# Moving decay blocks ahead of squares and norms on ScalarE, and a row scaling behind a residual add on VectorE, in a hybrid decoder layer

**Profiler page.** The page is one execution under the profiler, slowest core; times in us unless marked ns, Lnnn a source line. Parts: engine busy times, 40 slices in busy tenths (PEclk is TensorE's granted clock), DMA queues, the critical chain, the costliest instruction groups (busy, mean ns, idle before and its releaser), DMA issues. The chain is left out here.

```text
span 1315.4 us, 30282 instructions; the slowest of 8 cores (1307.6 to 1315.4 us)
## 1 busy us (share of the span) xinstructions
PE 1097.6 (83%) x8103; PEld 648.7 (49%) x8103; DVE 901.1 (69%) x1710; ACT 846.3 (64%) x1866; POOL 455.1 (35%) x935
## 2 busy tenths in 40 slices
PE   0251578898998989899998588999999999999996
PEld 0221455665666666666665343444444444445542
DVE  0034568788788888888787543993797499448962
ACT  1032677777787877777787424885688388657741
POOL 6003234344444344335334303850453065103300
PEclk9985899899998999999899889999999999999999
DMA  8993211121121212212216944962300310030002
GB/s 132 146 166 87 66 42 42 50 74 49 58 75 50 74 70 70 74 41 66 70 60 107 190 114 122 158 106 81 113 1 17 114 63 1 34 120 34 2 28 97
DMA packets 55882, 100.66 MB, mean 77 GB/s; under 512 B 8257, under 2 KB 35833, under 8 KB 55604
## 3 DMA queue, kind: packets, MB, share of 16 engines
q0 software_dynamic: 20832, 30.07, 15.9%
q1 hardware_dynamic: 34788, 67.58, 15.5%
q10 hardware_dynamic: 96, 1.08, 0.3%
HBM read 104.09 MB, written 25.76 MB: 99 GB/s over the span
## 5 line engine op out<-in xcount | busy, mean ns | idle before, releaser
L2173 PE MATMUL ps<-hnA,WA 128*128 128x512 bf16 x1408 | 309.6, 380 | 4.9 <-DVE hnA L1938 2.5
L1931 DVE SCALAR_TENSOR_TENSOR A<-R,vecB,A 128x512 f32<-128x512 f32 x352 | 243.5, 746 | 33.7 <-ACT A L2077 26.9
L2173 PEld LDWEIGHTS ps<-hnA,WA 128*128 128x128 bf16 x1408 | 136.2, 98 | 167.4 <-issue 8.1
L737 PE MATMUL ps<-hnA,WA 128*128 128x256 bf16 x1280 | 176.8, 285 | 37.0 <-ACT zy L1204 19.6
L1382 DVE SCALAR_TENSOR_TENSOR Acc<-Rst,vecA,Acc 128x256 f32<-128x256 f32 x384 | 166.5, 495 | 44.0 <-ACT Acc L1105 42.0
L2060 POOL COPY halo<-R 128x2 f32<-128x2 f32 x176 | 82.0, 466 | 279.7 <-ACT R L2076 274.1
L737 PEld LDWEIGHTS ps<-hnA,WA 128*128 128x128 bf16 x1280 | 124.8, 102 | 73.2 <-issue 49.7
L1986 PE MATMUL ps<-w_dn_sb,actT 128*128 128x512 bf16 x704 | 155.4, 379 | 1.5 <-DVE actT L1922 1.5
L2076 ACT ACTIVATE R<-ps 128x512 f32<-128x512 f32 x176 | 105.1, 597 | 52.9 <-PE ps L2173 39.5
L2077 ACT ACTIVATE A<-ps,vecB 128x512 f32<-128x512 f32 x176 | 136.1, 773 | 0.0
L1617 POOL COPY Rst<-halo 128x3 f32<-128x3 f32 x128 | 33.7, 264 | 270.7 <-DVE Acc L1382 255.2
(11 more groups left out here) (259 smaller groups left out, 1980.8 us busy)
## 6 DMA issues: line engine op xcount, KB each, us to landing
WA<-w_up POOLq DMA_DIRECT2D x10, 1024.0 KB, 17.0
xin<-x_p SPq DMA_DIRECT2D x16, 512.0 KB, 4.3
xres<-x_p SPq DMA_DIRECT2D x16, 512.0 KB, 5.1
x2s<-xres SPq DMA_DIRECT2D x16, 512.0 KB, 2.7
WA<-x2s SPq DMA_DIRECT2D x16, 512.0 KB, 3.6
y_p<-WA SPq DMA_DIRECT2D x16, 512.0 KB, 2.7
Hs<-st_ssm SPq DMA_DIRECT2D x48, 128.0 KB, 2.1
ssm_s<-Hs SPq DMA_DIRECT2D x48, 128.0 KB, 1.7
```

Of the source, the lines that this page charges most:

```text
L737: m = e.matmul(ps[:, bank, 0:T1], w_x_sb[:, kc, col:col + 128], hnT[t % 2][:, kc, :], start=kc == 0, stop=kc == 7)
L1931: e.scalar_tensor_tensor(At(half, fc), Rt(half, fc)[:, k:k + T2], fw(k, cc), At(half, fc), ALU.mult, ALU.add).then_inc(*up_dve.did(t, fc, ...
L2173: m = e.matmul(ps[:, 2 * half + fc % 2, :].rearrange("p (a b) -> p a b", a=2), w_up_of(kc, cc), hnA[:, :, kc, :], start=kc == 0, stop=kc == 7)
```

**Starting point.**

| what | value |
|---|---|
| median of 3 runs | 1318.39 us (1317.78 to 1320.91) |
| the profiled execution's own time | 1317.09 us |
| span of core 3 (first to last instruction) | 1315.4 us |
| spans of the 8 cores | 1307.6 to 1315.4 us |
| TensorE busy, of the span | 1097.6 us (83%) |
| VectorE busy | 901.1 us (69%) |
| ScalarE busy | 846.3 us (64%) |
| GpSimd busy | 455.1 us (35%) |

**Computes.**

```
diff  = acum[:, :, :, None] - acum[:, :, None]
decay = exp(where(causal, diff, -inf))            # 128 x 128 for each of 24 heads and each chunk
mix   = cb[..., None] * decay * dtc[:, :, None]
y     = einsum(mix, xc) + y_off + d_skip * xs     # chunk of 128 positions
y     = y * silu(z)
y     = rmsnorm(y, 4 groups of 384 columns)       # squares, mean, rsqrt, scale
x     = x + concat([y, y_pool]) @ w_out
```

**Patch.** On ScalarE, in each slot, E2 and the first tap move ahead of the two squares of `y`, and E3 moves ahead of `hn_square` and `rstd`. The second tap and E4 now stand ahead of `y_scale`, and `y_scale` between E4 and E5. In slot 15 `sample_rstd` moves from ahead of E3 to behind E5. On VectorE, `y_scale2` moves from behind M2 to behind the first `residual`.

```diff
                 end_scales(e, c)
+                decay_exp(e, c, 2)
+                group_tap(e, c, 0)
                 y_square(e, c - 1, 0)
                 y_square(e, c - 1, 1)
-                decay_exp(e, c, 2)
-                group_tap(e, c, 0)
+                decay_exp(e, c, 3)
                 hn_square(e, c + 4)
                 rstd(e, c)
+                group_tap(e, c, 1)
+                decay_exp(e, c, 4)
+                y_scale(e, c - 1, 1)
+                decay_exp(e, c, 5)
                 if c == NCH - 1:
                     sample_rstd(e)
-                decay_exp(e, c, 3)
-                y_scale(e, c - 1, 1)
-                group_tap(e, c, 1)
-                decay_exp(e, c, 4)
-                decay_exp(e, c, 5)
                 softplus(e, c)
...
                 mix(e, c, 2)
-                y_scale2(e, c - 1)
                 y_off(e, c, 2)
                 mix(e, c, 3)
                 residual(e, c - 2, 0)
+                y_scale2(e, c - 1)
                 gated(e, c, 1)
```

**After the run.** New time over old: 0.9904, so faster.

The changed kernel took 1306.78 us in the median of 4 runs, beside 1318.35 us for the kernel before; the ratio is 0.9904 with a 95% interval of 0.9884 to 0.9923. The forecast was 1303, with 1300 to 1306 as its own range. So 11.6 us were gained by the medians, some 12.7 by the ratio, and 15.3 expected. The profiled execution took 1306.37 us (10.7 less than the one of before); its slowest core is core 1, with a span of 1304.7 us.

What follows compares the result with a forecast made beforehand. TensorE was taken to bound the steady mixer, standing still some 7.7 us per pair of chunks. Gains of 5.5 + 2.0 + 7.8 = 15.3 us from 1318.39 gave 1303.1, rounded to 1303; own range 1300 to 1306, wider range 1297 to 1311.

Steps and rivals of the forecast that it cites:

- Even chunks, 5.5 us: Chunks 2 to 12: early E3 and later scaling let M3 end sooner, removing Y3's 0.92 us wait six times.
- The shared port: Even chunks: GpSimd's state term could block M3 on VectorE; a further 0.7 us hold would leave 3 us of 5.5.
- Odd chunks, 0 with bounds of -0.3 to +0.4 each: Chunks 3 to 13: no Y3 wait to remove; later tap and E5 absorbed by idle time, so value 0.
- Chunks 0 and 1, 0: Chunk 0 has no `y` of a chunk before; in chunk 1 E4 gains what E5 loses; value 0.
- Chunk 14, 2.0 us: Y3 earlier through early E2, E3 and M3; about 1.7 us if the weighing holds M2, 2.4 if M2 slips ahead.
- Chunk 15, 7.8 us: E3 ahead of `hn_square` ends the 12.11 us wait; row transposes start 7.5 us earlier, and short later waits shrink.
- The second phase: Has none of the moved steps; was to shift whole, starting 15 us earlier and lasting as long as before.
- Rival 1: Only chunks 14 and 15 pay, since VectorE loses to the later E5 in each slot; 1308.6 us, chance 0.18.
- Rival 2: More than counted: scaling saves VectorE time and M2 slips ahead of the weighing in other alignments; 1298 us, chance 0.08.
- Rivals 3 and 4: Slot 15's 12.11 us wait only moves, 1311 us, chance 0.05; or only chunk 14 pays, 1316 us, chance 0.05.
- rival 5: Slower: E5 behind tap and `y_scale` becomes last in each slot, delaying M5 and Y5; 1324 us, chance 0.04.
- the sign of success: In the changed profile, a pair of mixer chunks was to take near 74.3 us instead of 75.2.

Runs made afterwards that it cites:

- The filled kernels: Eight matmuls of 512 columns with unused result added in odd slots up to 13: to the changed kernel, ratio 0.9883; to the kernel before, 0.9976.
- the two runs on slot 15: Changed kernel with chunk 15's scaling ahead of the residual add again, ratio 0.9911; changed kernel with chunk 15's row loads issued in slot 14, 0.9876.

**Why the prediction was right and where it missed.**

**Even chunks, 5.5 us: the size right, the credit wrong in part.** They gained 5.4 us, and by the named steps: Y3's 0.92 us gone, the scaling at 1.06 us, E2's 0.39 us turned into a wait in front of Y2, E5 0.5 us later against the second tap (0.4 foretold) without reaching Y5. But the prediction gave the gain to E3 and the scaling together. The halves run alone show that E3's move brings nothing there: the scaling's move alone gives 6.2 us, ScalarE's alone loses 1.4. The prediction never asked what the new order does to `rstd`, though it moved two steps ahead of it. Because the scaling left M3's front, the delay of 2.3 us costs no more than 0.1 to 0.2 us a chunk (209.2 against 208.3 us in six).

**The shared port.** The rule of the Trainium skill weighed in the prediction, "SBUF — State Buffer", section "SBUF: two separate sides", held for M2 in the even chunks (2.38 us once more beside the weighing, which had started first) and did not hold M3 up there: it took 0.41 us at 493.15. By that rule the one that comes first gets the pair. VectorE came 0.02 us ahead of the state term at 493.17, which took 0.86 us instead of 0.72; the one before it was over at 493.21, too close to tell. The 3 us by the worse case did not come. In chunk 14 it was M3 that ran until the weighing was over (1.41 us).

**Odd chunks, 0 with bounds of -0.3 to +0.4 each: missed, by 3.1 us.** At full clock they are 0.1 to 0.2 us longer, within the bound. What the step left out is the clock: 12 more of 40 slots had a half clock stretch of some 1.5 us, 18 us over eight cores or 2.3 us on each. The filled kernels show that they hang on the wait for the gate's SiLU: the filling takes 5.7 us out of the odd chunks with the change and 3.3 without, 2.4 apart. That they became more frequent goes with VectorE's move: the seven unfilled kernels with it in the odd chunks have 31 to 36, the four without it there 11 to 20. Why is open: that the shorter even slots bring the stop to other moments is argued, not shown.

**Chunks 0 and 1, 0: missed, by 1.7 us.** Half of it lies in chunk 0, which takes 33.8 us on a core without half clock: 3 cores before and 7 after took over 35 us. In chunk 1 at equal clock ScalarE's order costs 0.4 us. Its longer half clock stretch (mean clock 0.91) was on 2 cores before and is on 5 after. Why there is more half clock here is open.

**Chunk 14, 2.0 us: the size near, the case mixed.** At equal clock it fell from 28.3 to 26.6 us. That is the 1.7 us foretold for an M2 still held by the weighing, but M2 slipped in before it, the case for which 2.4 us were foretold. Y3 came 3.0 us earlier behind E0; then the scaling took 2.46 us in its new place (2.30 before), and Y4 waited 1.10 us for M4. That the sum came out near is luck. Chunk 13 became 0.2 us longer, and the other 1.6 us of that row of the table are the clock stretch that the two chunks no longer have, which no step of the prediction foresaw.

**Chunk 15, 7.8 us: the mechanism right, the size 1.1 too large.** The mis-sized term is the chain from the landing of the rows to the row transposes. The working took it from core 3, where it lasted 19.73 us, and foretold 12.2; the means over eight cores are 19.2 before and 12.6 after, so 6.6 us and not 7.5. The landing itself came 0.3 us earlier behind E0 than before in the mean (13.4 and 13.7), and the short waits behind the transposes did not shrink by the 0.3 us foretold (that stretch grew by 0.2). The residual's wait for its own rows was not in the working at all. With the landing, which on core 1 came 0.7 us later than on core 3 before, it explains why Y4 stood 6.3 us and not 4.4, and the row transposes 0.8 and not 3. By the two runs on slot 15 it cost nothing: the landing is the bound. The prediction had named that landing as its uncertainty and had left its place in SyncE's list alone, and that was worth more (6.9 us) than any term of the sum but this one.

**The second phase** came 10.5 us earlier instead of 15 and as long as before, as said.

**The rivals.** Rival 1 (only the tail pays, 9.8 us, 1308.6) was as near as the forecast by its number. Chunks 13 to 15 gave 9.8 us and all the others 0.6 in the net. The median of 1306.8 lies 1.8 us from it and 3.7 from 1303.1; by the ratio the gain of 12.7 us lies midway. But its reason is not what the runs show: the even chunks did gain, and what took that back was half clock for the larger part, not a VectorE that loses by a later E5. That the whole came out between the two is in part luck, since 1.6 us of the tail's 9.8 are clock. Rival 2's early M2 was seen in chunk 14 and gave nothing extra. Rivals 3 and 4 are excluded by slot 15. The wrong part of rival 5 is instructive: the order of ScalarE can indeed make the kernel slower, but through `rstd` and VectorE, not through E5.

**A misread row.** The 75.2 us of the earlier trace rows are the width of the window, not the length of a pair of chunks. From E0 to E0 chunks 8 and 9 of core 3 took 35.71 + 38.55 = 74.3 us already before, the value named as the sign of success. In the changed kernel they take 73.6 us at full clock (34.9 + 38.7) and 75.0 with half clock (core 1). The sum of the forecast does not use that figure.

**What to carry to other kernels.**

When a step is moved forward on one engine, list every step that it overtakes, and ask of each which other engine waits for its result: here `rstd` was overtaken, and the same edit makes the kernel 0.4% slower without its partner and costs 0.1 to 0.2 us a chunk with it. When a stop goes away in front of a load's landing, look in the issuing queue for a wait that the load needn't stand behind. A gain in one place can come back as half clock in another; count slots at each clock before and after, and try whether filling the stop brings the clock back. Read a wait that depends on a transfer from every core: the slowest core need not be the usual one (here its rows landed at least 1.2 us sooner than on the others).

**What the runs showed of the hardware.**

- The same stop of 1.80 to 2.00 us is followed by half clock in some slots and not in others, on one core in one execution. Each such slot is about 1.5 us longer (40.1 instead of 38.6).
- Eight matmuls of 512 columns with an unused result (1.89 us in all), put into the stop, took the half clock out of all 40 odd slots. They cost nothing at full clock in chunks 3, 5 and 9 (38.6 to 38.7 us with and without them), and 0.2 us in chunk 13 (37.0 instead of 36.8).
- One instruction form on VectorE costs differently by what GpSimd does beside it: the three row scalings took 1.90 us beside the state terms, 2.46 us beside the pooling sums of chunk 14 and 1.06 us alone.
- A mix step (bf16, two inputs) took 2.38 us when GpSimd's weighing of 2.95 us had started ahead of it, and 0.74 us when it started 0.43 us ahead of the weighing, which then took 2.94 us (2.76 in the kernel before).
